# Token remainders moved from Pool to DVE, and high products first, in a hybrid decoder step on eight cores

**Trace summary.** How to read it: one execution, slowest core, us unless ns; L and a number is a source line. 1 busy time by engine, 2 the same in 40 slices (tenths; PEclk the granted TensorE clock), 3 DMA queues, 4 the chain that set the end, 5 groups by cost and what they waited for, 6 DMA issues and landing times.

```text
span 589.3 us, 9542 instructions; the slowest of 8 cores (585.2 to 589.3 us)
## 1 busy us (share of the span) xinstructions
PE 567.7 (96%) x3968; PEld 473.9 (80%) x3968; DVE 295.0 (50%) x551; ACT 180.6 (31%) x365; POOL 106.6 (18%) x79
## 2 busy tenths in 40 slices
PE   2899999999999999999999999999999999999998
PEld 2678887888877788875444589988899999999998
DVE  3369588936567746685689563144644220000000
ACT  3354465444045355431122112235521110000000
POOL 1134435631276434400000000000000000000000
PEclk9899999999999999999999999999999999999999
DMA  6999293620347529748869558587349999976860
GB/s 168 269 309 299 98 264 72 178 55 0 100 117 184 103 71 215 91 148 208 268 190 315 183 198 265 178 241 260 92 162 298 342 338 313 293 262 205 239 198 13
DMA packets 21867, 114.94 MB, mean 195 GB/s; under 512 B 2960, under 2 KB 5904, under 8 KB 12816
## 3 DMA queue, kind: packets, MB, share of 16 engines
q1 hardware_dynamic: 21824, 114.33, 67.7%
HBM read 111.68 MB, written 13.64 MB: 213 GB/s over the span
## 4 chain that ended last, share of the span: by engine, by line
PE 82%; DVE 10%; DMA 3%; issue 2%; ACT 2%; POOL 0%; SPq 0%; DVEq 0%; ACTq 0%
PE ps L420 41%; PE ps L443 7%; PE ps L444 7%; PE ps L445 7%; DMA w<-i_w_pieces 3%; DVE acc L1739 2%; DVE sc L1488 2%; PE ps L463 1%; PE ps L1473 1%; PE ps L1549 1%; PE ps L1300 1%; PE ps L532 1%; PE ps L465 1%; PE ps L464 1%; PE ps L385 1%
## 5 line engine op out<-in xcount | busy, mean ns | idle before, releaser
L443 PE MATMUL ps<-w_hi,x_hi 128*128 128x512 f32 x208 | 86.8, 417 | 16.3 <-DVE w_lo L604 13.1
L640 POOL TENSOR_TENSOR x_lo<-xa,x_hi 128x512 fp32r<-128x512 f32 x52 | 77.0, 1482 | 129.5 <-ACT x_hi L632 129.4
L444 PE MATMUL ps<-w_lo,x_hi 128*128 128x512 f32 x208 | 83.7, 403 | 0.0
L445 PE MATMUL ps<-w_hi,x_lo 128*128 128x512 f32 x208 | 83.5, 402 | 0.0
L443 PEld LDWEIGHTS ps<-w_hi,x_hi 128*128 128x128 f32 x208 | 40.0, 192 | 28.1 <-issue 13.5
L420 PE MATMUL ps<-w,xr 128*128 128x512 f32 x136 | 60.3, 595 | 0.0
L1739 DVE SCALAR_TENSOR_TENSOR acc<-w,xs,acc 128x512 f32<-128x512 f32 x67 | 58.7, 876 | 2.6 <-DMA w<-i_w_pieces 0.3
L632 ACT ACTIVATE x_hi<-xa 128x512 fp32r<-128x512 f32 x52 | 32.4, 629 | 82.2 <-PE ps L445 57.7
L420 PEld LDWEIGHTS ps<-w,xr 128*128 128x128 f32 x136 | 25.4, 190 | 29.7 <-issue 29.7
L445 PEld LDWEIGHTS ps<-w_hi,x_lo 128*128 128x128 f32 x208 | 40.1, 193 | 9.6
L444 PEld LDWEIGHTS ps<-w_lo,x_hi 128*128 128x128 f32 x208 | 40.2, 193 | 7.9
(11 more groups left out here) (304 smaller groups left out, 925.7 us busy)
## 6 DMA issues: line engine op xcount, KB each, us to landing
w<-i_w_pieces SPq DMA_DIRECT2D x43, 1024.0 KB, 8.8
w_last<-i_w_pieces SPq DMA_DIRECT2D x9, 1024.0 KB, 9.5
kmt<-i_w_pieces SPq DMA_DIRECT2D x8, 1024.0 KB, 10.3
w_late<-i_w_pieces SPq DMA_DIRECT2D x8, 1024.0 KB, 9.3
xt<-i_xt SPq DMA_DIRECT2D x12, 512.0 KB, 10.7
w<-i_w_down SPq DMA_DIRECT2D x7, 704.0 KB, 7.4
xa<-i_xa SPq DMA_DIRECT2D x6, 512.0 KB, 14.9
w_late<-i_w_down SPq DMA_DIRECT2D x4, 704.0 KB, 7.7
```

The costliest lines, as they stand in the source:

```text
L443: pe.matmul(out, x_hi, w_hi, start=(k == 0), stop=False)
L444: pe.matmul(out, x_hi, w_lo, start=False, stop=False)
L445: last = pe.matmul(out, x_lo, w_hi, start=False, stop=(k == KD - 1))
L640: pool.tensor_tensor(self.x_lo[q][:, slot], self.x_part(v, half), self.x_hi[q][:, slot].bitcast(F32), ALU.subtract).then_inc(s["xl_set"], 1)
```

**Starting point.**

| | before |
|---|---|
| median of 3 runs | 591.74 us |
| profiled execution: time, span of the slowest core | 591.12 us, 589.3 us |
| TensorE (PE) busy | 567.7 us, 96% |
| DVE, ACT, POOL busy | 295.0, 180.6, 106.6 us |
| x_lo on Pool (L640), 52 of 128x512 | 77.0 us, mean 1482 ns |
| w_lo on DVE (L604), 40 of 128x512 | 35.9 us, mean 955 ns |
| sample products on DVE (L1739), 67 of 128x512 | 58.7 us, mean 876 ns |
| granted TensorE clock, 15 to 30 us, and 30 to 590 us | 0.89, 1.00 |

**Reference program.**

```python
def _project(x, pos, norm1_g, w_in, b_if, q_norm_g, k_norm_g):
    h = _rmsnorm(x, norm1_g)
    z = jnp.einsum('btd,de->bte', h, w_in)              # d = 1024, e in pieces of 512
    qa, ka, va, qm, km, vm, om, gif, ga, gb = jnp.split(z, offs, axis=-1)
    ...
    ig = gif[..., :MLSTM_HEADS]
    lf = jax.nn.log_sigmoid(gif[..., MLSTM_HEADS:])
...
o_att_p, kv_p = _prompt_attention(qa, ka, va)            # windowed softmax attention, 3 groups
(C_p, n_p, m_p), h_p = _mlstm_prompt(qm, km, vm, ig, lf) # matrix memory over the tokens
y_prompt = _merge_and_ffn(...)                           # gates, w_o, SwiGLU
```

**Change tried.** Every x_lo moves from Pool to DVE and gets a fixed place in DVE's queue. On TensorE each half of a unit first issues its products with x_hi and only then waits for x_lo. A wait for w_hi is added, since w_lo no longer always comes ahead of the first use. On ACT the second halves of the first two token tiles are rounded ahead of weight k 6. On DVE the gate rows are cut in two; the second part runs a unit later.

```diff
--- before.py
+++ after.py
@@ -431,21 +431,25 @@
         pe, s, unit = self.nc.tensor, self.s, self.units[u]
         out, p = self.ps[:, u % 2, 0:CW], unit.piece
         q = SPLIT.index(p)
-        for k in ks:
-            half, kk = divmod(k, KD // 2)
-            if kk == 0:
-                pe.wait_ge(s["xl_set"], self.turns[u, half])
-            if new:
-                pe.wait_ge(s[("wl_even", "wl_odd")[k % 2]], KD // 2 * q + k // 2 + 1)
-            w_hi, w_lo = self.w_hi[q][:, k, :], self.w_part(self.w_lo, p, k)
-            slot = self.x_slot(u, half)
-            x_hi, x_lo = self.x_hi[q][:, slot, kk, :], self.x_lo[q][:, slot, kk, :]
-            pe.matmul(out, x_hi, w_hi, start=(k == 0), stop=False)
-            pe.matmul(out, x_hi, w_lo, start=False, stop=False)
-            last = pe.matmul(out, x_lo, w_hi, start=False, stop=(k == KD - 1))
-            if q == 0 and kk == KD // 2 - 1:
+        for half in sorted({k // (KD // 2) for k in ks}):
+            slot, mine = self.x_slot(u, half), range(half * KD // 2, (half + 1) * KD // 2)
+            x_hi, x_lo = self.x_hi[q][:, slot], self.x_lo[q][:, slot]
+            pe.wait_ge(s["xh_set"], self.turns[u, half])
+            for group in (mine[0:2], mine[2:4]) if q == 0 else (mine,):
+                for k in group:
+                    if new:
+                        pe.wait_ge(s["wh_set"], KD * q + k + 1)
+                    pe.matmul(out, x_hi[:, k % 4, :], self.w_hi[q][:, k, :], start=(k == 0), stop=False)
+                for k in group:
+                    if new:
+                        pe.wait_ge(s[("wl_even", "wl_odd")[k % 2]], KD // 2 * q + k // 2 + 1)
+                    pe.matmul(out, x_hi[:, k % 4, :], self.w_part(self.w_lo, p, k), start=False, stop=False)
+            pe.wait_ge(s["xl_set"], self.turns[u, half])
+            for k in mine:
+                last = pe.matmul(out, x_lo[:, k % 4, :], self.w_hi[q][:, k, :], start=False, stop=(k == KD - 1))
+            if q == 0:
                 last = self.pe_logits(unit.i, half)
-            if k == KD // 2 - 1:
+            if half == 0:
                 last.then_inc(s[unit.half[0]], 1)
                 if u == self.first["v0"] + 3:
                     self.turn_pre_pe()
@@ -455,14 +459,16 @@
 
         pe, s, unit = self.nc.tensor, self.s, self.units[u]
         half = unit.i % 2
-        pe.wait_ge(s["xl_set"], self.turns[u, half])
+        x_hi, x_lo, out = self.x_hi[0][:, half], self.x_lo[0][:, half], self.ps[:, u % 2, 0:CW]
+        pe.wait_ge(s["xh_set"], self.turns[u, half])
         for m in range(4):
             if unit.i == 0:
                 pe.wait_ge(s["kwl_set"], m + 1)
-            x_hi, x_lo, out = self.x_hi[0][:, half, m, :], self.x_lo[0][:, half, m, :], self.ps[:, u % 2, 0:CW]
-            pe.matmul(out, x_hi, self.kw_hi[:, m, :], start=(m == 0), stop=False)
-            pe.matmul(out, x_hi, self.kw_lo[:, m, :], start=False, stop=False)
-            last = pe.matmul(out, x_lo, self.kw_hi[:, m, :], start=False, stop=(m == 3))
+            pe.matmul(out, x_hi[:, m, :], self.kw_hi[:, m, :], start=(m == 0), stop=False)
+            pe.matmul(out, x_hi[:, m, :], self.kw_lo[:, m, :], start=False, stop=False)
+        pe.wait_ge(s["xl_set"], self.turns[u, half])
+        for m in range(4):
+            last = pe.matmul(out, x_lo[:, m, :], self.kw_hi[:, m, :], start=False, stop=(m == 3))
         return last
 
     def turn_pre_pe(self):
@@ -587,6 +593,9 @@
             act.wait_ge(s["w_used"], 2 * SPLIT[q - 1] + half + 1)
             act.wait_ge(s["acc_set"], 1)
         for k in range(half * KD // 2, (half + 1) * KD // 2):
+            if q == 0 and k == 6:
+                self.split_x_act(0, 1)
+                self.split_x_act(1, 1)
             if q == 0 and k % 4 == 0:
                 act.wait_ge(self.first_in[half], 16)
             elif q == 0 and k % 4 == 2:
@@ -631,19 +640,18 @@
             act.wait_ge(self.xb_in, 64)
         act.activation(self.x_hi[q][:, self.x_slot(v, half)], self.x_part(v, half), ACT.Copy).then_inc(s["xh_set"], 1)
 
-    def split_x_pool(self, v, half):
-
-        pool, s, unit = self.nc.gpsimd, self.s, self.units[v]
+    def split_x_dve(self, v, half):
+
+        dve, s, unit = self.nc.vector, self.s, self.units[v]
         q = SPLIT.index(unit.piece) if unit.kind == "n" else 0
-        pool.wait_ge(s["xh_set"], self.turns[v, half])
+        dve.wait_ge(s["xh_set"], self.turns[v, half])
         slot = self.x_slot(v, half)
-        pool.tensor_tensor(self.x_lo[q][:, slot], self.x_part(v, half), self.x_hi[q][:, slot].bitcast(F32),
+        dve.tensor_tensor(self.x_lo[q][:, slot], self.x_part(v, half), self.x_hi[q][:, slot].bitcast(F32),
                            ALU.subtract).then_inc(s["xl_set"], 1)
 
     def split_pool(self, v):
 
         for half in range(2):
-            self.split_x_pool(v, half)
             if v == self.first["v0"] + 4:
                 self.weigh_pre(self.nc.gpsimd, 2 + half)
             before = self.split[self.split.index(v) - 1]
@@ -661,8 +669,8 @@
         v = self.first["v0"] + 6 + i
         self.split_x_act(v, i % 2)
 
-    def pre_pool(self, i):
-        self.split_x_pool(self.first["v0"] + 6 + i, i % 2)
+    def pre_dve(self, i):
+        self.split_x_dve(self.first["v0"] + 6 + i, i % 2)
 
     def split_act(self, i):
 
@@ -680,18 +688,16 @@
             self.split_x_act(v, 1)
 
     def split_dve(self, i):
+        if i == 2:
+            for half in range(2):
+                self.split_x_dve(self.first["vm0"], half)
+        elif i == 6:
+            for half in range(2):
+                self.split_x_dve(self.first["k0"], half)
         if i in (2, 5):
             p = PIECE[{2: "vm0", 5: "k0"}[i]]
             self.split_w_dve(p, 0)
             self.split_w_dve(p, 1)
-
-    def split_pool_first(self, i):
-        if i == 2:
-            for half in range(2):
-                self.split_x_pool(self.first["vm0"], half)
-        elif i == 6:
-            for half in range(2):
-                self.split_x_pool(self.first["k0"], half)
 
     def pool_unit(self, u):
         v = self.next_split(u)
@@ -796,6 +802,7 @@
         pre = v0 + 6
         at[km + 7] += [("gates", 0)]
         at[v0] += [("logs", 0), ("spread", 0)]
+        at[v0 + 1] += [("rows", 0)]
         at[v0 + 3] += [("later", 0), ("kept", 0), ("pre", 0), ("kept", 1), ("later", 1)]
         at[v0 + 4] += [("pre", 1)]
         for i in range(KD - 2):
@@ -895,8 +902,6 @@
         act.wait_ge(s["wif_in"], 16)
         act.activation(self.wif_hi[:], self.wif[:], ACT.Copy).then_inc(s["wif_his"], 1)
         self.split_w_act(0, 1)
-        self.split_x_act(0, 1)
-        self.split_x_act(1, 1)
         act.wait_ge(s["par_in"], 16)
         act.wait_ge(s["mean_in"], 16)
         self.norm_square(0)
@@ -932,27 +937,39 @@
         dve, s = self.nc.vector, self.s
         dve.wait_ge(s["par_in"], 16)
         self.first_gain(0, 0)
+        self.split_x_dve(0, 0)
         for k in range(2):
             self.split_w_lo(dve, 0, k)
         self.first_gain(1, 0)
         for k in range(2, 4):
             self.split_w_lo(dve, 0, k)
+        self.split_x_dve(1, 0)
         dve.wait_ge(s["wif_his"], 1)
         dve.tensor_tensor(self.wif_lo[:], self.wif[:], self.wif_hi[:].bitcast(F32), ALU.subtract).then_inc(
             s["wif_los"], 1)
+        self.split_w_lo(dve, 0, 4)
         self.first_gain(0, 1)
         self.first_gain(1, 1)
-        self.split_w_dve(0, 1)
+        self.split_x_dve(0, 1)
+        self.split_w_lo(dve, 0, 5)
+        self.split_x_dve(1, 1)
         self.norm_gain(2)
+        for k in range(6, KD):
+            self.split_w_lo(dve, 0, k)
         self.norm_dve(0)
+        self.norm_dve(1)
+        self.split_x_dve(2, 0)
         self.norm_gain(3)
-        self.norm_dve(1)
+        self.split_x_dve(2, 1)
         self.single_dve()
         for c in range(4, TILES):
+            self.split_x_dve(c - 1, 0)
             self.sample_product(0, range(2 * c - 8, 2 * c - 6))
+            self.split_x_dve(c - 1, 1)
             self.norm_gain(c)
             self.norm_dve(c - 2)
         for half in range(2):
+            self.split_x_dve(TILES - 1, half)
             self.sample_product(PIECE["v0"], range(4 * half, 4 * half + 4))
             self.norm_dve(TILES - 2 + half)
 
@@ -1125,6 +1142,13 @@
         dve.wait_ge(s["g_ab"], 1)
         link(dve.tensor_scalar(z[f8, :], z[f8, :], 0.0, None, ALU.min))
         self.spread_dve(0)
+
+    def gate_rows_pre(self, i):
+
+        dve, s, link = self.nc.vector, self.s, self.dve.link
+        h8, f8 = slice(0, H), slice(32, 40)
+        z, a, b, m = self.rows_z, self.rows_a, self.rows_b, self.rows_m
+        pre = slice(0, HALF)
         dve.wait_ge(s["g_ln"], 1)
         keep = self.c("keep", h8)
         link(dve.tensor_tensor(a[h8, pre], z[f8, pre], a[f8, pre], ALU.subtract))
@@ -1746,15 +1770,21 @@
 
         dve, s, unit = self.nc.vector, self.s, self.units[u]
         name = unit.name
```

(17 more changed lines are left out.)

**Predicted.** TensorE was taken to bound the kernel where the change acts, waiting only for operands over the first 215 us. Terms: +0.5 + 3.0 + 0.5 for the clock - 2.1 = +1.9 us, so 593.6 us, range 589.8 to 597.0.

**Outcome.** The kernel now needs 1.3% more time.

| | before | after |
|---|---|---|
| median | 591.59 us | 599.02 us |
| ratio, 95% interval | | 1.0126, 1.0106 to 1.0146 |
| profiled execution: time, span of the slowest core | 591.12, 589.3 us | 599.00, 597.2 us |
| TensorE busy | 567.7 us | 570.0 us |
| DVE, ACT, POOL busy | 295.0, 180.6, 106.6 us | 297.0, 180.6, 17.1 us |

The four executions after took 598.61, 599.00, 599.05 and a disturbed 665.70 us, which the ratio leaves out. The forecast was 593.6 us, range 589.8 to 597.0.

What follows compares the result with a forecast made beforehand.

Steps and rivals of the forecast that it cites:

- Elsewhere DVE's added 52 x 0.7 = 36 us fit: Outside the named stages: token remainders added to DVE fit, since a unit lasts 5.6 us and more; nothing in the sum.
- The first stage: Kernel start: the 2.50 us gap moves to weight 6's remainder behind tile 2's gain, growing to some 4 us; +0.5 us.
- The wait at v0's second unit: Opening of v0: token remainder comes behind DVE's spread, so TensorE newly waits 3.0 us, 2.5 if the spread runs faster.
- 0.5 us in the sum for the clock: Behind the v0 wait: a fall of the clock may add 1 to 2 us; counted as +0.5 us.
- The gain at vm1's opening: vm1's opening: four waits for weight remainders mostly go, with high products first and DVE not slowed by Pool; -2.1 us.
- a way to 589.4 us: Strongest opposite case: tile 2 lands earlier, v0 wait only about 2 us, first stage's 2.5 and vm1's 2.1 us won.

**Why the prediction was wrong.**

The direction was right and the size was not: 593.6 us was forecast, range 589.8 to 597.0, and 599.02 us was measured, 7.4 us above the kernel before and not 2. The main cause of the slowdown is the order of DVE's queue after the token remainders came into it, and not DVE's load. With the remainders back on Pool, and TensorE's new order kept, the kernel took 1.0015 of the time before (592.5 us). With the remainders left on DVE and three groups of its instructions moved to other places in the queue (the reciprocal of the km stage, the token remainders of v0's second unit, and the remainders of weights 6 and 7) it took 0.9955 (588.9 us), against 1.0126 as changed, and DVE was busy for the same 297 us.

- "Elsewhere DVE's added 52 x 0.7 = 36 us fit", with nothing for it in the sum: this is the step that failed. The amount was nearly right (36.7 us, and 5.5 us of the short units) and it did fit, since DVE's busy time rose only from 295.0 to 297.0 us. But fitting was taken as costing nothing, and these places cost 5.66 us. In the km stage (km is the first piece that TensorE works on) the reciprocal that ACT's eviction waits for now stood behind two token remainders, four sample products and a gain, and the next x_hi stood behind that eviction: a ring of 8.17 us against TensorE's 7.12 us a unit. The stage grew by 2.65 us. With the reciprocal alone moved ahead, the stage was 39.97 us again and the kernel took 1.0079 of the time before instead of 1.0126, 2.8 us less.
- The same step failed in the short units with qm and vm0, which took another 2.14 us that the forecast didn't have, and in k0, 0.87 us. By the trace, DVE stood 2.65 us in front of the last v0 tile's remainder with the weighing of the keys behind it, ACT waited 2.98 us for those keys, and TensorE 1.26 us for an eviction of ACT behind them; 0.6 us went on a remainder behind the last gate rows, and 0.6 us on one in k0. No run moved these places, so this part is read from the trace and not shown by an experiment. The timeline of core 0 after:

```profile
112.32 0.80 DVE L649 TENSOR_TENSOR x_lo<-xa,x_hi 128x512 fp32r<-128x512 f32 x1 [2.65 <-ACT x_hi L641]
...
115.84 1.24 ACT L502 ACTIVATE kw_hi<-km_pre 128x512 fp32r<-128x512 f32 x2 [2.98 <-DVE km_pre L494]
...
119.26 0.50 PE L467 MATMUL ps<-kw_hi,x_hi 128*128 128x512 f32 x1 [1.26 <-ACT v L765]
```

- The first stage, forecast at +0.5 us: the mechanism held and the size was off. A wait of about 4 us for weight 6's remainder behind tile 2's gain was forecast, and it was 3.5 us on core 0, 4.7 us on core 6 and 0.9 us on core 7. On core 0, the one whose rows were read, the stage grew by 0.55 us (35.90 to 36.45), as forecast. But the time is that of the slowest core, and the place ties TensorE to a DMA that lands at another time on each core: DVE began tile 2's gain between 20.26 and 25.41 us, and the stage ended between 31.34 and 38.95 us, before between 31.67 and 35.90. The term was +3.05 us from slowest to slowest. Both ends come from one execution each, in which the gain of the slowest core also began 1.07 us later than before, so how much of the 3.05 us would come back in every execution is not shown. With the two weight remainders moved ahead of the gain the kernel took 1.0043 (594.1 us), 4.9 us less than as changed, and the slowest core ended the stage at 33.03 us.
- The wait at v0's second unit, forecast at 3.0 us (2.5 without Pool beside it) with 0.5 us in the sum for the clock: the mechanism was right, and the term of 3.5 us came to 2.31 us on the slowest core. The wait was 2.1 us: the small copy ahead of DVE's spread of the norm took 0.81 us before, with Pool at work, and 0.18 us after, so the spread began 2.04 us behind TensorE's broadcast product and not 2.68 us; it lasted 3.21 us both times. On six cores the clock then fell (on core 0 to 0.55 from 94.0 to 97.4 us), and the way from the broadcast product to the end of v0 grew by 3.65 us there; on cores 4 and 6 the clock stayed up and it grew by 2.34 us. That the slowest core was one of these two is chance. With the two remainders moved ahead of the spread the kernel took 1.0073 (595.9 us), 3.1 us less than as changed.
- The gain at vm1's opening, forecast at 2.1 us: 3.17 us. The four waits of 0.5 us went, and the stage lost more than they held. Both parts of the change are needed for it: with TensorE's new order and the remainders on Pool the gain was only 0.44 us, and with the remainders on DVE and TensorE's former order it was 1.52 us.

The weight remainders of that opening show how. DVE by shape, before (181 to 196 us), after (core 6, 190 to 205 us), and with the remainders back on Pool (core 7, 181 to 196 us):

```profile
L604 DVE TENSOR_TENSOR w_lo<-w,w_hi 128x512 fp32r<-128x512 f32 x8 | 10.4, 1365 | 3.2 <-ACT w_hi L594 3.2
```
```profile
L613 DVE TENSOR_TENSOR w_lo<-w,w_hi 128x512 fp32r<-128x512 f32 x8 | 5.0, 686 | 0.0
```
```profile
L613 DVE TENSOR_TENSOR w_lo<-w,w_hi 128x512 fp32r<-128x512 f32 x8 | 9.5, 1255 | 3.2 <-ACT w_hi L603 3.2
```

The same instruction takes 1365 and 1255 ns with Pool at work and 686 ns without. The Trainium skill, "SBUF — State Buffer", section "SBUF: two separate sides", says that a DVE instruction with two SBUF inputs and a GpSimd instruction that reads SBUF take turns on one shared pair of ports, and that the later one blocks for the whole of the other. The trace agrees: both instructions here have two SBUF inputs, and DVE's time doubles only where Pool runs. Over the eight cores of the profile before, such a subtraction of 128x512 took 0.68 us on average with Pool idle and 1.52 us with Pool at work for nearly all of it.

The sum: 0.5 + 3.5 - 2.1 = 1.9 us was forecast; from slowest core to slowest core 3.05 + 2.31 - 3.17 = 2.19 us came of these same terms, and 2.65 + 2.14 + 0.87 = 5.66 us of the places that were taken to cost nothing, 7.85 us in all. That 2.19 us lie so near to 1.9 us is luck: the three terms were off by +2.55, -1.19 and -1.07 us, which nearly cancel. How the loss divides between the first two terms also depends on the core: core 0 after, 0.6 us shorter in span, has +0.55 us in the first stage and +3.61 us in v0's.

The forecast also named a way to 589.4 us, the first stage's 2.5 and vm1's 2.1 us won against a v0 wait of 2 us. These numbers give 589.1 us, and both lie below the low end of the stated range, 589.8 us.

The Trainium skill, "TensorE: Matmul & The Clock Gate", section "Architectural detail: the array is 16× 32×32, not 1× 128×128", states that ScalarE and VectorE take their instructions strictly in order. The trace agrees: on core 6 DVE stood idle for 3.65 us in front of tile 2's gain, until 25.41 us, while weight 6's high part had been ready since 21.55 us, and made the remainder of that weight only behind the gain, at 26.55 us.

**What to carry to other kernels.**

When work moves to an engine with time to spare, its busy time says little; write down, for each instruction moved, what it waits for and what stands behind it in that queue, and look for a small result (here a reciprocal of 0.15 us) that another engine waits for. Follow such a wait until it comes back to its start: if the turn is longer than the bounding engine's step, it costs the difference at every step. Nothing that TensorE needs soon should stand behind a wait for a DMA, and the price of such a place is read from all cores, since the slowest one pays it.

**What was not expected.**

- Half of the time of the weight remainders at vm1's opening (10.4 us before, 5.0 us after) was waiting for Pool: taking 90 us of work off Pool (106.6 to 17.1 us) and giving DVE 42.2 us left DVE's busy time 2.0 us higher. The sample products fell from a mean of 876 to 775 ns and the weight remainders from 955 to 686 ns.
- The same 2.10 us wait of TensorE at v0's second unit let the clock fall on six cores and not on the two others, at 1.3 us of difference. A shorter wait did it too: with all three moves in, TensorE waited 1.27 us at the first short unit, behind eight products of one column, and the clock after it was 0.51 on core 2 and 1.00 on core 0, at 0.7 us of difference.
- Three moves of a few lines turned a ratio of 1.0126 into 0.9955, and their single gains (2.8, 3.1 and 4.9 us) added up to 10.8 us against 10.1 us measured together, which is within their noise of some 1.8 us each.
